# Order of the 64x64 matmuls in a chunked delta-rule scan: heads outside and directions inside, or the reverse

### What does this kernel compute?

```python
def gated_delta_chunked(q, k, v, g, beta, state0):
    ...
    u = t_inv @ vb
    w = t_inv @ (kb * jnp.exp(gc)[..., None])
    ...
    def step(S, inp):
        q_h, k_t, u_i, w_i, a_i, gl = inp
        v_new = u_i - w_i @ S
        o = q_h @ S + a_i @ v_new
        S = S * jnp.exp(gl)[..., None, None] + jnp.swapaxes(k_t, -1, -2) @ v_new
        return S, o

    s_final, o = lax.scan(step, state0, (q_head, k_tail, u, w, attn_intra, g_last))
...
oc_f, s_f = gated_delta_chunked(qc, kc, vc, g_c[:, :, 0], b_c[:, :, 0], s0)
oc_b, s_b = gated_delta_chunked(rev(qc), rev(kc), rev(vc), rev(g_c[:, :, 1]), rev(b_c[:, :, 1]), s0)
ol_f, _ = gated_delta_chunked(ql, kl, vl, g_l[:, :, 0], b_l[:, :, 0], s_f)
ol_b, _ = gated_delta_chunked(rev(ql), rev(kl), rev(vl), rev(g_l[:, :, 1]), rev(b_l[:, :, 1]), s_b)
```

### What does the change do?

The loops over heads and directions in `each` are exchanged. The same 16 matmuls with the same operands are issued: before as head 0 forward, head 0 backward, head 1 forward, and so on, after as all 8 heads forward, then all 8 backward. Semaphores and waits stay where they are.

```diff
                     def each(bank, lhs, rhs, by_chunk_out):
-                        for h in range(HEADS):
-                            hs = slice(h * CH, h * CH + CH)
-                            for d in range(2):
-                                tl, cs, ds_ = where[d]
+                        for d in range(2):
+                            tl, cs, ds_ = where[d]
+                            for h in range(HEADS):
+                                hs = slice(h * CH, h * CH + CH)
                                 o = ps[cs if by_chunk_out else ds_, bank, hs]
                                 ins = pe.matmul(o, lhs(d, tl, cs, ds_, h, hs), rhs(d, cs, ds_, hs), start=True, stop=True)
                         return ins
```

### What does the profiler show before the change?

The page is one execution under the profiler, slowest core; times in us unless marked ns, Lnnn a source line. Parts: engine busy times, 40 slices in busy tenths (PEclk is TensorE's granted clock), DMA queues, the critical chain, the costliest instruction groups (busy, mean ns, idle before and its releaser), DMA issues.

```text
span 2488.4 us, 40507 instructions
## 1 busy us (share of the span) xinstructions
PE 2170.9 (87%) x17769; PEld 1299.8 (52%) x17769; DVE 819.4 (33%) x1639; ACT 426.4 (17%) x808; POOL 0.2 (0%) x4
## 2 busy tenths in 40 slices
PE   4999688877969999994976778989999999999996
PEld 2445577765537888672845433433334346545633
DVE  1320775767352222215226534111001211311222
ACT  2220222224322122213213310000000000000000
POOL 0000000000000000000000000000000000000000
PEclk8999899998989999996988877999999999999998
DMA  9252231322002322221321126999655899999995
GB/s 337 102 203 87 69 131 43 104 70 68 1 1 68 99 84 89 81 80 36 102 104 68 51 104 264 408 410 411 228 185 188 334 407 408 392 408 410 407 411 204
DMA packets 160509, 476.34 MB, mean 191 GB/s; under 512 B 8292, under 2 KB 34389, under 8 KB 147925
## 3 DMA queue, kind: packets, MB, share of 16 engines
q1 hardware_dynamic: 160341, 473.80, 50.4%
HBM read 472.73 MB, written 1.05 MB: 190 GB/s over the span
## 4 chain that ended last, share of the span: by engine, by line
PE 63%; DVE 8%; DMA 3%; ACT 2%; issue 1%; SPq 0%; DVEq 0%; ACTq 0%
PE ps L1163 20%; PE ps L1174 10%; PE ps L979 10%; PE ps L687 4%; PE ps L997 4%; PE ps L637 3%; PE ps L955 3%; PE ps L1004 2%; DMA mem<-in_o_exp_down 2%; PE ps L1129 2%; PE ps L1138 2%; PE ps L906 1%; PE ps L932 1%; DVE mem L2215 1%; DMA mem<-in_o_exp_up 1%
## 5 line engine op out<-in xcount | busy, mean ns | idle before, releaser
L1163 PE MATMUL ps<-mem 128*32 128x256 f32 (+3 forms) x5120 | 560.8, 433 | 24.0 <-issue 8.0
L1163 PEld LDWEIGHTS ps<-mem 128*32 128x32 f32 (+1 forms) x5120 | 244.4, 122 | 310.1 <-issue 226.2
L637 PE MATMUL ps<-const,mem 128*128 128x128 f32 (+3 forms) x853 | 150.0, 318 | 171.4 <-DVE mem L1646 76.6
L1174 PE MATMUL ps<-mem 128*32 128x256 f32 (+1 forms) x2240 | 273.9, 465 | 5.3 <-DMA mem<-in_o_exp_down 5.3
L1251 ACT ACTIVATE mem<-ps 128x512 f32<-128x512 f32 (+7 forms) x276 | 148.5, 539 | 707.5 <-PE ps L637 307.6
L637 PEld LDWEIGHTS ps<-const,mem 128*128 128x128 f32 (+3 forms) x853 | 113.5, 163 | 259.7 <-issue 204.1
L979 PE MATMUL ps<-r,r 128*128 128x512 f32 x1056 | 242.4, 392 | 5.1 <-DVE r L1652 5.1
L979 PEld LDWEIGHTS ps<-r,r 128*128 128x128 f32 x1056 | 200.1, 190 | 47.2 <-DVE r L1652 5.3
L2205 DVE TENSOR_TENSOR mem<-mem,ps 128x256 f32<-128x256 f32 (+2 forms) x56 | 27.3, 518 | 498.0 <-PE ps L1163 497.9
L1174 PEld LDWEIGHTS ps<-mem 128*32 128x32 f32 (+1 forms) x2240 | 105.6, 121 | 158.9 <-issue 116.5
L1576 ACT ACTIVATE mem<-ps 128x256 f32<-128x256 f32 (+2 forms) x56 | 23.4, 464 | 694.9 <-PE ps L1163 694.9
(11 more groups left out here) (279 smaller groups left out, 1907.3 us busy)
## 6 DMA issues: line engine op xcount, KB each, us to landing
mem<-in_o_exp_gate SPq DMA_DIRECT2D x112, 1024.0 KB, 18.3
mem<-in_o_exp_up SPq DMA_DIRECT2D x112, 1024.0 KB, 15.8
mem<-in_o_exp_down SPq DMA_DIRECT2D x112, 1024.0 KB, 15.6
mem<-in_e_mod_w SPq DMA_DIRECT2D x12, 2048.0 KB, 13.2
mem<-in_o_mod_w SPq DMA_DIRECT2D x12, 2048.0 KB, 9.1
mem<-in_e_ffn_gate SPq DMA_DIRECT2D x11, 1024.0 KB, 5.4
mem<-in_e_ffn_up SPq DMA_DIRECT2D x11, 1024.0 KB, 7.9
mem<-in_e_w_in SPq DMA_DIRECT2D x5, 2048.0 KB, 18.0
```

What stands on the lines that cost most here:

```text
L637: return pe.transpose(ps[0:dst_p, bank, j * P:j * P + cols], src, ident[0:k, 0:k])
L1163: ins = pe.matmul(ps[g.size * s:g.size * s + g.size, bank, 0:cols], xs[:, k, g.slots], w[:, kk, cols * s:cols * s + cols], start=(k == 0), ...
L1174: ins = pe.matmul(ps[g.size * o:g.size * o + g.size, m.d_bank(c, g.b), 0:g.ys], turned[:, g.b, j, g.size * s:g.size * s + g.size], w[:, f, ...
```

### How fast was the old version?

| | |
|---|---|
| time, median of 3 runs | 2489.01 us (2488.21 to 2490.25) |
| the profiled execution's own time | 2490.25 us |
| its span in the profile | 2488.4 us |
| PE (matmul) busy | 2170.9 us, 87% |
| PEld (weight load) busy | 1299.8 us, 52% |
| VectorE busy | 819.4 us, 33% |
| ScalarE busy | 426.4 us, 17% |
| mean granted TensorE clock | 0.936 of full |
| L871 (the scan's matmuls): records, first and last start | 1280, 379.9 and 547.2 us |

### Faster or slower?

Slower: a run takes 1.6% more time than it did.

| | before | after |
|---|---|---|
| median, us | 2489.43 (2488.21 to 2490.25, 4 runs) | 2522.53 (2516.21 to 2540.18, 4 runs) |
| ratio | | 1.0157, interval 1.0118 to 1.0197 |
| profiled execution's own time, us | 2490.25 | 2541.35 |
| its span, us | 2488.4 | 2539.6 |
| its mean granted clock | 0.936 | 0.921 |

The changed kernel is slower by about 33 us, and its executions differ among themselves: the ones at 2516 us have a mean clock of 0.932 to 0.935, those at 2540 us one of 0.921. Of all 13 executions on record, from 2516.21 to 2541.35 us, the middle one took 2530.03 us, so the median of four in the table lies at the low side. The profiled one is the longest.

What follows compares the result with a forecast made beforehand. The scan was taken as bound by TensorE: 1280 records x (61 - 31.4) ns = +38 us (+34 at 58 ns), against 2489 us unchanged, gave 2527 us, range 2513 to 2548; slower 0.92, same 0.06, faster 0.02.

Steps and rivals of the forecast that it cites:

- Two matmuls at once before, one after: In the scan, records 31.4 ns apart meant two matmuls in opposite quarters; eight in one quarter wait, 58 to 61 ns.
- Weight loads hidden: In the scan, weight loads of 64 columns should hide behind the matmul of the same length, adding nothing.
- The 90 ns: Cost of a scan record if weight loads don't hide behind the matmuls: about 90 ns, +75 us in all.
- Nearly all of it on the path: Nearly every nanosecond added per scan record shows in the 5.86 us step; no later DMA wait gives it back.
- The cost of a record: 1280 scan records x (61 - 31.4) ns = +38 us, or +34 us at 58 ns; step about 10.6 us.
- the change of direction: Between eight forward and eight backward matmuls in the scan, the only place still overlapping; no size given.
- The clock: Record costs in the scan were taken from rows at clock 1.00; no term for a lower clock.

### Why was the prediction right, and where it was not?

**The main cause.** Exchanging the loops puts eight 64x64 matmuls in a row into the same quarter of the TensorE array, where they no longer run beside each other. At the same full clock a scan of 640 matmul records (two a matmul) went from 23.4 to 35.0 us, 23.3 us for the two scans, of the 33 us by which the median rose. Most of the rest is put down to a second cost: in some executions the granted clock falls to 0.50 within the scan and doesn't come back before its end, which made a scan up to 49.4 us long.

**Two matmuls at once before, one after: right.** The prediction concluded from 31.4 ns a record against 58 to 61 ns for the same number of columns in full-height matmuls that two records ran side by side. In added series of 64 records at full clock one quarter took 3.94 us, two quarters in turn 2.08 us and all four in turn 1.16 us. It made no difference whether rows, columns or both alternated, though where the rows alone did, the PSUM bank alternated with them. The Trainium skill, "TensorEngine Tiling (Array Packing)", section Key Properties, says that different tiles of the array can execute weight loads and matmuls in parallel; these series agree, 2.08 against 3.94 us. The Trainium skill, "TensorE: Matmul & The Clock Gate", Part 3 on packing small matmuls, says that a weight load overlaps matmuls in flight only when the row group differs; here the series with the same rows and alternating columns took the same 2.08 us as the one with alternating rows, and over 2.10 us its matmuls were busy for 2.10 and its weight loads for 2.03, so for these shapes the measurement decides against that limit.

**Weight loads hidden: right.** The prediction let the weight loads hide behind the matmuls. A long one-quarter series took 46.8 us for 800 records, 58.5 ns each, the low end of the prediction's 58 to 61 ns, and over 46.8 us of it the matmuls were busy for 46.8 and the weight loads for 46.7 us. The 90 ns that it gave for visible weight loads, for which it named no row, didn't occur.

**Nearly all of it on the path: right.** The prediction had every nanosecond added to a record show in the step. TensorE worked 5.17 us of each step of 5.86 us before, and the wait for ScalarE's copy is 0.70 us before and 0.69 us after. Nothing later gave the time back on the scale of the loss: in the profiled execution, which was 51.2 us longer, the scans account for 51.9 us.

**The cost of a record: this term was too large.** The prediction took 61 ns for all 1280 records, +38 us, and a step of 10.6 us. At full clock a step takes 8.62 us (+2.76), and a record on the average 7.93 us / 160 = 49.6 ns. The prediction said that only the change of direction would still overlap, and then counted nothing for it. Each change of quarter saves 0.18 us, about three records, in the added series, and a group has one within it and, but for one place in each scan, one at its end; at that place the matmuls took 8.11 instead of 7.93 us, 0.18 us more. With runs of four heads instead of eight, three changes within a group instead of one, a scan took 28.4 us and the kernel 2501.1 us against 2488.3.

**The clock: missing in the sum.** The prediction took the full clock as given. In the profiled execution after the change both scans fell to 0.50 after 15 us, and the steps went from 7.93 to 14.03 us of work. That added up to 14.4 us per scan, and is the likely reason why the executions differ by 24 us (2516 to 2540): their mean clock goes from 0.935 down to 0.921 with the time. What was shown of it:

- Once down, the new order didn't raise it: begun at 0.50, a one-quarter stream stayed there for 85.6 us and the new order for 81.0 us, always busy, while the alternating stream was at 1.00 after 4.7 us (one execution each). The Trainium skill, "TensorE: Matmul & The Clock Gate", section Why this matters for your kernels, says to keep TensorE busy continuously to get to the full clock; here that was not sufficient, 85.59 us busy of 85.59 us at 0.50.
- Of the eight scans in the new order that were profiled (with variants that only add matmuls between or ahead), four fell, 15, 15, 32 and 2.4 us after their start, and none of the four rose again before its end. Of ten profiled scans in the order of before and two with runs of four, none fell.
- What starts the fall isn't settled. One quarter alone, and the new order with its waits, both put behind 13 to 21 us of whole-array matmuls, held 1.00 for 46.8 and 69.3 us, the first in two executions and the second in one, which doesn't exclude chance where half of the real scans held it too. 20.9 us of such matmuls ahead of each real scan left four executions between 2573 and 2601 us, a spread as wide as without them.
- Not all of it lies in the scans. The stretch between them, whose work is the same in every kernel, took 119.6 to 121.0 us in five traces with the order of before, at a mean clock of 0.94 to 0.96, and 121.2, 125.6 (runs of four), 125.9, 127.7 and 135.3 us in the five others, at 0.87 to 0.93. Why isn't shown.

So the total, 2527 predicted and 2522.5 measured, came out close by luck, because two errors have opposite signs: the record rate costs 23 us and not 38, and the clock, which wasn't counted, is left with about 10 us. These 10 us are the difference of 33 and 23 and not measured by themselves; by the middle one of all 13 executions, 2530.0 us, they would be about 17.

### What carries over to other kernels?

Small matmuls that use a part of the array should be issued so that neighbours lie in different parts, by rows or by columns; runs of two are harmless (2.13 against 2.08 us for 32 matmuls), runs of four already cost (2.69 us), and all in one part nearly doubles the time (3.94 us). Loop order on TensorE is part of its speed, even where operands, count and waits are the same. And a stream that leaves most of the array unused has to be priced at both clock levels: look at the granted clock over the very stretch, and take several executions, as one alone showed 27 and another 51 us of loss.

### What was not expected of the hardware?

- Four quarters in rotation: 32 matmuls in 1.16 us against 2.08 for two quarters and 3.94 for one, so the order of before isn't the limit either. Nothing was tried with it in the scan.
- Being busy didn't by itself bring the clock back: at 0.50, a stream that was busy 100% of 81 us stayed there, and another with matmuls of the same shape in another order was at full clock after 4.7 us.
- At full clock, each change of quarter after a run of four or eight matmuls saves up to 0.18 us, about three records. That the next quarter's records begin before the last ones of the quarter before are through is my reading of it.
- 20.9 us of dense matmuls ahead of each scan made the changed kernel 55 us slower, fastest execution against fastest on the same chip (2573.26 against 2517.85), where the added work itself is 41.7 us: the unchanged stretch between the scans took 135.3 us instead of 125.9, at a clock of 0.87 instead of 0.89.
